# Down-projection of twenty feature tiles as block products: seven products for eight, on halves of the tokens

## The chip, the cores and the metric

One core of one Trainium2 chip. The time is device microseconds of one launch; several launches are run, and their median counts. One further launch is taken by the profiler, and all rows below come from it. Engines: PE is TensorE (PEld its weight loads), DVE VectorE, ACT ScalarE, POOL GpSimd; SP issues the transfers (DMAs).

## The reference, cut to what matters

Two layers run on a prompt of 1024 tokens and on 8 single sample tokens with states of their own; the kernel works on all 1032 token columns at once. A layer is a mixer (a convolution module in the first, sliding-window attention in the second) and then a ConvFFN, with D_MODEL = 1024 and D_FF = 2816:

```
def _conv_ffn(h, hist, w_in, w_dw, b_dw, w_down):
    gu = h @ w_in
    g, u = gu[..., :D_FF], gu[..., D_FF:]
    if hist is None:
        hist = jnp.zeros((h.shape[0], FFN_CONV_WIDTH - 1, D_FF), g.dtype)
    full = jnp.concatenate([hist, g], axis=1)
    gc = _causal_dwconv(full, w_dw, b_dw)
    return (jax.nn.silu(gc) * u) @ w_down, full[:, -(FFN_CONV_WIDTH - 1):]
...
        out, nh = _conv_ffn(h, hist, ffn_w_in[i], ffn_w_dw[i], ffn_b_dw[i], ffn_w_down[i])
        new_ffn.append(nh)
        x = x + out
```

The change is about the product with `w_down`, 2816 features by 1024 outputs. All of it is in float32.

## The kernel before, in words

**Three passes.** A float32 operand is kept as two parts: the hi is a copy of it in the type `fp32r`, the lo is what is left, float32 minus hi. Every product of two operands takes three passes on TensorE: hi by hi, hi by lo, lo by hi (`PASSES`, line 2202). Below, a *copy* is the making of a hi (mostly on ScalarE), a *split* the making of a lo by a subtraction (on VectorE or GpSimd).

**Layout.** Features lie in tiles of 128 on the partitions, the 1032 tokens in the free dimension. X, the running sum, is eight tiles in SBUF that stay there. A ConvFFN has two phases; in the first, D_FF is 22 feature tiles, each of which yields a gate row block, a value row block and from both a *mid tile*, 128 features by 1032 tokens.

**First phase.** The first two feature tiles (`ND`) go through `dense` (L2219): gate and value weights by the normalized X. The other twenty (`FA`) go through `products` (L2263) as *block products*: the weights of a tile in four quarters, the operand in halves of the tokens (`HT` = 516 columns), and seven products (`NU`) of sums of them where a plain multiplication has eight. A product is 24 matmuls of 258 columns; a tile is 7 x 24 = 168. What each engine does for a tile:
- SP loads the four weight quarters (`in_quarter`, L511).
- VectorE makes four weight sums (`first_weight_sums` L1490 and L1494, `last_weight_sums` L1501 and L1504), and with the products in PSUM the gate half (`first_half`: an add at L1433, a multiplication at L1436, then `taps` L1423 and L1425; `second_half`: L1453, L1455), the values' upper half (`upper_half`, L1445), and the mid tile (`values`, L1466 to L1474: two instructions for each half of the tokens).
- ScalarE copies the weights of a product, its *unit* (`unit_hi`, L1877), copies three products from PSUM to SBUF (`copied`, L1895), scales the gate half (`gate_half`, L1884) and applies SiLU (`silu_half`, L1890).
- GpSimd splits each unit (`minus_hi`, L782): seven subtractions of 128x512.
- SP stores the finished mid tile to DRAM (`store_mid`, L539).

The activations' operand sums for these products (`operand_sums`, `last_operand_sum`, copies at L1854) are made once per layer; the last four of them are needed from the second of the first tile's products on.

**Second phase.** `down` (L2311) multiplies the mid tiles, in groups of up to four (`MGROUPS`, six groups), by `w_down`: for each group and each of the eight output tiles m, three passes over the group's tiles in three column ranges of 344:

```
for t in range(hi - lo):
    if m == 0:
        pe.wait_ge(s_mid, l * FT + lo + t + 1)
    for q, (wp, hp) in enumerate(PASSES):
        for c in range(NCH):
            last = matmul(PS[:, 3 * side + c, 0:CH], unit(wp, u)[:, t * P:(t + 1) * P], ...
```

SP reloads the group's mid tiles (`load_mid`, L555) and loads the weights (`down_quarter`); ScalarE copies the mid tiles (`mid_hi`, L1902); VectorE splits them (`mid_lo`, L1510) and adds each output tile from PSUM to X (`x_add`, L1087); GpSimd copies and splits the weights (`down_unit`, L810 and L812). In group 1 TensorE also transposes the gate rows that go out as new state (`gate_rows`, L2342); ScalarE takes them from PSUM (`take_gate_rows`). In the first layer ScalarE's queue issues, between the phases, four transfers from the old states to the new ones (`state_copies`, the *state copies* below). The order on each engine is that in which the code is written; engines wait for one another through counting semaphores.

PSUM has eight banks of 2 KB a partition; a product takes a *slot* of two banks (`z_slot`, `V_SLOT`, `Y_SLOT`), since 516 columns are computed as 2 x 258.

## Time and profile before

| | |
|---|---|
| median of 3 runs | 2362.94 us (2360.22 to 2365.5) |
| profiled execution | 2360.05 us; its span 2358.2 us |
| granted TensorE clock, mean over the span | 0.976 of full speed |
| TensorE busy | 2254.1 us, 96% of the span |
| VectorE busy | 1383.8 us, 59% |
| GpSimd busy | 858.9 us, 36% |
| ScalarE busy | 767.6 us, 33% |
| bytes moved | 181.46 MB, mean 77 GB/s |

A timeline row has the start, the busy time of one or several like instructions in a run, engine, line, operation, output and input by their names, the shape and the count; in brackets, how long the engine had idled and on what it had waited. Names are those of the memory: MG and MF are the mid tiles with their hi and lo parts and their float32, W the units, RAW and WF their float32, WK the work tiles, H, TS, T3H and others the operands.

### The profile page before, as it was taken

How to read it: one execution, taken by the hardware profiler on the slowest of the kernel's cores; microseconds unless marked ns; L12 is line 12 of the kernel's file. 1: busy time of each engine (PE TensorE's matmuls, PEld its weight loads, DVE VectorE, ACT ScalarE, POOL GpSimd, SP SyncE). 2: the span in 40 equal slices, each digit the busy share in tenths (PEclk: the TensorE clock that was granted, in tenths of full speed). 3: DMA queues.
4: the chain of work that ended last, by engine and by line, in shares of the span. 5: the costliest groups of instructions: out<-in, count | busy, mean ns of one | idle time of the engine just before them, and what ended most of it. 6: DMA issues, size and time to landing. Idle time of an engine off the chain costs nothing. (4 is left out here: it accounts for less than half of the span.)

```text
span 2358.2 us, 38985 instructions
## 1 busy us (share of the span) xinstructions
PE 2254.1 (96%) x16034; PEld 2199.6 (93%) x16034; DVE 1383.8 (59%) x1661; ACT 767.6 (33%) x1302; POOL 858.9 (36%) x627
## 2 busy tenths in 40 slices
PE   7999987999999999999999989899899999999998
PEld 6999987999999999999989967799899999999998
DVE  4755656386666666333364589737766666643335
ACT  5111115144444444010030078514444444421003
POOL 2235431324444444333334234332344444433331
PEclk9999997999999999999999989999999999999999
DMA  7323231112222223532122120011222222252222
GB/s 219 72 59 85 73 99 56 45 50 73 82 79 79 79 75 108 181 101 81 52 48 56 37 61 1 19 45 36 77 82 81 77 81 76 71 178 84 81 57 79
DMA packets 226464, 181.46 MB, mean 77 GB/s; under 512 B 16817, under 2 KB 211137, under 8 KB 225951
## 3 DMA queue, kind: packets, MB, share of 16 engines
q1 hardware_dynamic: 219115, 169.73, 24.3%
q10 hardware_dynamic: 7176, 9.27, 1.5%
q8 instruction: 127, 2.08, 0.4%
q14 instruction: 46, 0.38, 0.1%
HBM read 132.67 MB, written 35.57 MB: 71 GB/s over the span
## 5 line engine op out<-in xcount | busy, mean ns | idle before, releaser
L2219 PE MATMUL PS<-H,W 128*128 128x344 f32 x3312 | 536.7, 323 | 8.9 <-DVE H L1049 4.1
L2219 PEld LDWEIGHTS PS<-H,W 128*128 128x128 f32 x3312 | 528.7, 190 | 12.1 <-issue 6.4
L2311 PE MATMUL PS<-MG,W 128*128 128x344 f32 x3168 | 506.0, 322 | 11.9 <-DVE MG L1510 8.2
L2311 PEld LDWEIGHTS PS<-MG,W 128*128 128x128 f32 x3168 | 503.7, 190 | 12.7 <-issue 8.5
L2263 PE MATMUL PS<-H,W 128*128 128x258 f32 x3840 | 477.4, 283 | 4.5 <-POOL W L782 4.5
L2263 PEld LDWEIGHTS PS<-H,W 128*128 128x128 f32 x3840 | 469.4, 190 | 5.1 <-DVE WK L1381 5.1
L1087 DVE TENSOR_TENSOR X<-PS,X 128x1032 f32<-128x1032 f32 (+1 forms) x104 | 128.1, 1232 | 330.8 <-PE PS L2311 292.9
L753 POOL CAST W<-RAW 128x1024 fp32r<-128x1024 f32 x52 | 76.6, 1473 | 513.6 <-issue 226.9
L782 POOL TENSOR_TENSOR W<-WF,W 128x512 fp32r<-128x512 f32 x120 | 160.4, 1340 | 248.3 <-DVE WK L1494 151.3
L2263 PE MATMUL PS<-TS,W 128*128 128x258 f32 x1920 | 241.7, 286 | 7.8 <-ACT WK L1895 7.8
L2263 PEld LDWEIGHTS PS<-TS,W 128*128 128x128 f32 x1920 | 237.9, 193 | 8.1 <-ACT WK L1895 8.1
L782 POOL TENSOR_TENSOR W<-RAW,W 128x512 fp32r<-128x512 f32 x100 | 130.0, 1300 | 210.3 <-ACT W L1877 210.3
L810 POOL CAST W<-RAW 128x512 fp32r<-128x512 f32 (+1 forms) x96 | 58.6, 610 | 335.9 <-PE PS L2311 294.1
L755 POOL TENSOR_TENSOR W<-RAW,W 128x1024 fp32r<-128x1024 f32 x52 | 144.0, 2769 | 4.2
L1433 DVE TENSOR_TENSOR PS<-PS,WK 128x516 f32<-128x516 f32 x40 | 28.2, 704 | 169.2 <-PE PS L2263 169.2
L1902 ACT ACTIVATE MG<-MF 128x1032 fp32r<-128x1032 f32 x44 | 45.6, 1059 | 243.0 <-DMA MF<-mid_spill 242.8
L812 POOL TENSOR_TENSOR W<-RAW,W 128x512 fp32r<-128x512 f32 (+1 forms) x96 | 117.4, 1223 | 7.7
L2474 PE MATMUL PS<-PB,EB 128*128 128x256 f32 x864 | 108.9, 288 | 10.8 <-issue 7.5
L2474 PEld LDWEIGHTS PS<-PB,EB 128*128 128x128 f32 x864 | 107.8, 196 | 11.6 <-issue 8.1
L1877 ACT ACTIVATE W<-WF 128x512 fp32r<-128x512 f32 x120 | 75.8, 632 | 125.8 <-DVE WF L1501 66.1
L2263 PE MATMUL PS<-T3H,W 128*128 128x258 f32 x640 | 109.9, 283 | 0.0
L1423 DVE SCALAR_TENSOR_TENSOR WK<-WK,FPAR 128x516 f32<-128x516 f32 x80 | 61.6, 770 | 81.2 <-ACT WK L1884 81.2
(263 smaller groups left out, 2863.3 us busy)
## 6 DMA issues: line engine op xcount, KB each, us to landing
RAW<-in_ffn_w_in SPq DMA_DIRECT2D x280, 128.0 KB, 2.9
mid_spill<-WK SPq DMA_DIRECT2D x44, 516.0 KB, 2.7
MF<-mid_spill SPq DMA_DIRECT2D x44, 516.0 KB, 6.1
RAW<-in_ffn_w_down SPq DMA_DIRECT2D x160, 128.0 KB, 2.9
RAW<-in_conv_w_pw SPq DMA_DIRECT2D x48, 256.0 KB, 4.1
PB<-GS SPq DMA_DIRECT2D x128, 64.0 KB, 2.0
RAW<-in_attn_w_qkv SPq DMA_DIRECT2D x24, 256.0 KB, 3.8
WK<-in_ffn_w_in SPq DMA_DIRECT2D x40, 128.0 KB, 2.9
```

What stands on the lines that cost most here:

```text
L753: nc.gpsimd.tensor_copy(W[:, slot, 0, :], RAW[:, slot, :]).then_inc(s_hi, hi.up())
L755: nc.gpsimd.tensor_tensor(W[:, slot, 1, :], RAW[:, slot, :], W[:, slot, 0, :].bitcast(F32), ALU.subtract).then_inc(s_w, ready.up())
L782: nc.gpsimd.tensor_tensor(unit(1, n), src, unit(0, n).bitcast(F32), ALU.subtract).then_inc(s_ul, 1)
L810: nc.gpsimd.tensor_copy(unit(0, u)[:, 0:n], raw_quad(q)[:, 0:n]).then_inc(s_uh, 1)
L812: nc.gpsimd.tensor_tensor(unit(1, u)[:, 0:n], raw_quad(q)[:, 0:n], unit(0, u)[:, 0:n].bitcast(F32), ALU.subtract).then_inc(s_ul, 1)
L1087: v.tensor_tensor(x, side(s), x, ALU.add).then_inc(s_pr, pr.up())
L1423: v.scalar_tensor_tensor(t, GB[:, 1 + lo:1 + hi], fpar(f, base + FR_W + 1), t, ALU.mult, ALU.add).then_inc(s_v, own.up())
L1877: F_(unit(0, n), src, ACT.Copy).then_inc(s_uh, 1)
L2219: last = matmul(PS[:, 3 * side + c, 0:CH], W[:, slot, wp, k * P:(k + 1) * P], H[:, hp, k, c * CH:(c + 1) * CH], start=(k == 0 and q == 0), ...
L2263: last = matmul(PS[:, 2 * slot + c, 0:QC], unit(wp, w0)[:, j * P:(j + 1) * P], operand(hp, j)[:, c * QC:(c + 1) * QC], start=(opened and j ...
L2311: last = matmul(PS[:, 3 * side + c, 0:CH], unit(wp, u)[:, t * P:(t + 1) * P], MGR[b][:, t, hp, c * CH:(c + 1) * CH], start=(t == 0 and q = ...
L2474: last = matmul(PS[:, 6 + g % 2, (g // 2) * SPP:(g // 2 + 1) * SPP], EB[:, g % 2, wp, NPH * (NLAG - 1 - j):NPH * (NLAG - j), :].rearrange( ...
```

## The change

It computes the second phase by block products too, for the twenty mid tiles that the first phase's block products yield.

- **Sets.** Four mid tiles make a group of two pairs; five groups (`NG`), and for each group two halves of the outputs: ten *sets* a layer. In a set seven units i are multiplied by column tiles x = 0 and 1: 14 products of 12 matmuls of 258 columns. Their order is `ORDER`, so that the thirteenth product (r = 12, counting from 0) is unit 6 with x = 0. Each takes a slot of two banks. TensorE waits before a product for the unit's split (`s_ul`), in even sets for the operand's split, and for the add to X that frees the slot's banks or must be done before (`s_br`).
- **The two dense tiles** come last: `down(l, m)`, 8 x 18 matmuls of 344 columns, then the gate rows beside them.
- **VectorE** adds every product to X (`add_product`, L1670: 14 a set, half an X tile each, one input in PSUM). It makes the four weight sums of a set (`first_block_sums` behind the twelfth product's add for the next set, `third_block_sum` and `fourth_block_sum` behind the third and the fourth), and most splits of operands (`operand_lo`, L1648): those of the next group, one behind each add from the fifth to the eleventh product (in sets 0 and 1 at other places, in the last two sets none, or the dense tiles' two). Four splits stand ahead of the last `second_half` of the first phase.
- **Pair sums.** Besides the mid tile, of which the even ones now go to X's tile 6 (`EVEN`), VectorE makes three sums or differences of token halves for each pair (`values`, `pair_sums`), into X's tile 7 and a work tile: four subtractions of 128x516 for two tiles. X's tiles 6 and 7 are stored to DRAM ahead of this and loaded again during sets 0 and 1.
- **SP** stores a pair's seven operands (`store_pair`, 4 transfers, 1.85 MB) instead of two mid tiles, loads them per group (`load_operands`, 14 transfers of 264 KB) and the weights (`set_quarter`).
- **GpSimd** splits the seven units of a set (`block_units`, L845), and in sets 0 and 1 five operands, two halves each (`operand_lo`, L869).
- **ScalarE** copies the units (`block_hi`, L2103) and operands (`operand_hi`, L2109); in odd and even sets half a group's operands each.
- **Start of the block products** of the first phase: ScalarE's first `copied` stands ahead of the four copies of the last operand, no longer behind them.
- **Gate rows** move to the end of the second phase.

```diff
+ORDER = [(0, 0), (1, 0), (1, 1), (0, 1)] + [(i, x) for i in range(2, 7) for x in range(2)]
+BEFORE_ON_BANKS = {2: 0, 3: 1, 4: 2, 5: 3, 6: 5}
+BY_POOL = {0: (2, 5, 6), 1: (5, 6)}
...
+            def block_products(l, s):
+                g, before = s // 2, 14 * (l * NSET + s)
+                for r, (i, x) in enumerate(ORDER):
+                    n = UA + NU * s + i
+                    slot = (V_SLOT, Y_SLOT)[x] if i in (0, 2, 4) else (0, 3)[x]
+                    pe.wait_ge(s_ul, l * UL + n + 1)
+                    if i in BEFORE_ON_BANKS:
+                        pe.wait_ge(s_br, before + PLACE[BEFORE_ON_BANKS[i], x] + 1)
...
+                    for j in range(2):
+                        if s % 2 == 0 and (i, x) in ((0, 0), (1, 0), (2, 0), (3, 0), (4, 0), (5, 0), (6, 0)):
+                            split_done(l, g, i, j)
+                        for q, (wp, hp) in enumerate(PASSES):
+                            for c in range(2):
+                                last = matmul(PS[:, 2 * slot + c, 0:QC], unit(wp, n)[:, (2 * j + x) * P:(2 * j + x + 1) * P],
+                                              operand(g, i, j, hp)[:, c * QC:(c + 1) * QC],
...
+                    last.then_inc(s_bd, 1)
...
+                def block_set(s):
+                    for r in range(14):
+                        add_product(s, r)
+                        if r == 2:
+                            third_block_sum(s)
+                        elif r == 3:
+                            fourth_block_sum(s)
+                        elif r == 11:
+                            if s + 1 < NSET:
+                                first_block_sums(s + 1)
+                        elif s == 0 and r == 7:
+                            pair_sums(FT - 1)
+                        elif s + 1 < NSET and r in {0: (0, 1, 4, 5, 12, 13), 1: (4, 5, 6, 7, 8, 9, 10, 12)}.get(s, range(4, 11)):
+                            next_lo()
+                        elif s + 1 == NSET and r in (5, 8):
+                            first_mid_lo(0 if r == 5 else 1)
...
+                def pair_sums(f):
+                    v.tensor_tensor(T13[:, HT:T], MM[:, HT:T], EVEN[:, HT:T], ALU.subtract).then_inc(s_v, own.up())
+                    v.tensor_tensor(T2M, MM[:, HT:T], T13[:, 0:HT], ALU.subtract).then_inc(s_v, own.up())
+                    dve.wait_ge(s_v, own.at())
+                    v.tensor_tensor(EVEN[:, HT:T], MM[:, 0:HT], T2M, ALU.subtract).then_inc(s_tt, 1)
...
+            def store_pair(l, j):
+                sp.wait_ge(s_tt, l * NPAIR + j + 1)
+                for at, src in ((0, MM), (2, T13), (4, EVEN)):
+                    sp.dma_start(MD[j, at:at + 2].rearrange("o p n -> p o n"),
+                                 src.rearrange("p (o n) -> p o n", o=2)).then_inc(s_ps, 16)
+                sp.dma_start(MD[j, 6], T2M).then_inc(s_ps, 16)
...
-                for j in range(KP):
-                    last_operand_hi(j)
                 unit_hi(ND, 2)
                 for f in range(ND, FT):
                     unit_hi(f, 3)
                     copied(f, 0, S1P, z_slot(f), s_p1)
+                    if f == ND:
+                        last_operand_hi(0)
```

ScalarE where the first phase's block products start (L1877 and L2066 copy weights, L1854 and L2043 an operand, L1895 and L2084 the first product). Before:

```order
L1877 ACTIVATE W<-RAW 128x512 [waits dense_done,raw_quarter_loaded0]
L1877 ACTIVATE W<-WF 128x512 [waits weight_sum_ready]
L1854 ACTIVATE H<-HF 128x516 [waits operand_sum_ready] x4
L1877 ACTIVATE W<-WK 128x512 [waits dense_done,weight_sum_ready]
L1877 ACTIVATE W<-RAW 128x512 [waits dense_done,raw_quarter_loaded1]
L1895 ACTIVATE WK<-PS 128x516 [waits product_done]
```

Now:

```order
L2066 ACTIVATE W<-RAW 128x512 [waits dense_done,raw_quarter_loaded0]
L2066 ACTIVATE W<-WF 128x512 [waits weight_sum_ready]
L2066 ACTIVATE W<-WK 128x512 [waits dense_done,weight_sum_ready]
L2066 ACTIVATE W<-RAW 128x512 [waits dense_done,raw_quarter_loaded1]
L2084 ACTIVATE WK<-PS 128x516 [waits product_done]
L2043 ACTIVATE H<-HF 128x516 [waits operand_sum_ready]
```

The four operand copies stood ahead of the copy of the product; now the first stands behind it, and the others further on.

VectorE in the down-projection. Before, at its start (L1510 splits a mid tile, L1466 to L1474 finish the last mid tile, L1087 adds to X):

```order
L1510 TENSOR_TENSOR MG<-MF,MG 128x1032 x2
L1466 TENSOR_TENSOR PS<-PS,WK 128x2x258
L1469 TENSOR_TENSOR WK<-PS,WK 128x516
L1472 TENSOR_TENSOR PS<-PS,WK 128x2x258
L1474 TENSOR_TENSOR WK<-PS,WK 128x516
L1510 TENSOR_TENSOR MG<-MF,MG 128x1032 x2
L1087 TENSOR_TENSOR X<-PS,X 128x1032 x2
L1510 TENSOR_TENSOR MG<-MF,MG 128x1032
```

Now, in a set in the middle (L1625 and L1628 are the set's first weight sums, L1635 and L1643 the third and fourth, L1670 adds a product to X, L1648 splits half an operand of the next group):

```order
L1625 TENSOR_TENSOR WF<-RAW,WK 128x512
L1628 TENSOR_TENSOR WK<-WF,RAW 128x512
L1670 TENSOR_TENSOR X<-PS,X 128x516 x5
L1635 TENSOR_TENSOR WF<-RAW 128x512
L1670 TENSOR_TENSOR X<-PS,X 128x516
L1643 TENSOR_TENSOR WF<-RAW,WK 128x512
L1670 TENSOR_TENSOR X<-PS,X 128x516
L1648 TENSOR_TENSOR OP<-OPF,OP 128x516
L1670 TENSOR_TENSOR X<-PS,X 128x516
L1648 TENSOR_TENSOR T3L<-T3F,T3L 128x516
```

Where VectorE added a whole X tile and then split a mid tile at times, it now adds half a tile for each product, with a weight sum or a split between adds.

GpSimd in the second set (L845 splits a unit, L869 half an operand of the next group), now:

```order
L845 TENSOR_TENSOR W<-WF,W 128x512 [waits weight_unit_hi] x2
L869 TENSOR_TENSOR OP<-OPF,OP 128x516 [waits operand_hi] x2
L845 TENSOR_TENSOR W<-WK,W 128x512 [waits weight_unit_hi]
L869 TENSOR_TENSOR OP<-OPF,OP 128x516 [waits operand_hi] x2
L845 TENSOR_TENSOR W<-RAW,W 128x512 [waits weight_unit_hi] x2
```

Two operands' splits stand around the last unit's (its float32 lies in a work tile here, hence WK); before, GpSimd had copies and splits of weights alone in this phase.

## Rows read from the trace of the kernel before

**Rows 1.** The page's first part: busy time of each engine, share, instructions.

```profile
PE 2254.1 (96%) x16034; PEld 2199.6 (93%) x16034; DVE 1383.8 (59%) x1661; ACT 767.6 (33%) x1302; POOL 858.9 (36%) x627
```

**Rows 2.** Timeline, TensorE, second ConvFFN, from block products into the down-projection.

```profile
2080.83 64.96 PE L2311 MATMUL PS<-MG,W 128*128 128x344 f32 x396 [4.09 <-DVE MG L1510]
...
2170.51 164.14 PE L2311 MATMUL PS<-MG,W 128*128 128x344 f32 x1044
```

**Rows 3.** Timeline, TensorE, the same place in the first ConvFFN.

```profile
941.03 25.34 PE L2311 MATMUL PS<-MG,W 128*128 128x344 f32 x144 [4.10 <-DVE MG L1510]
970.09 41.34 PE L2311 MATMUL PS<-MG,W 128*128 128x344 f32 x252 [3.73 <-POOL W L812]
```

**Rows 4.** Timeline, VectorE, the same instruction of two tiles in succession.

```profile
1703.77 0.70 DVE L1433 TENSOR_TENSOR PS<-PS,WK 128x516 f32<-128x516 f32 x1 [3.95 <-PE PS L2263]
...
1724.01 0.70 DVE L1433 TENSOR_TENSOR PS<-PS,WK 128x516 f32<-128x516 f32 x1 [3.95 <-PE PS L2263]
```

**Rows 5.** Timeline, TensorE, the first products of the first phase, both ConvFFNs.

```profile
535.55 5.24 PE L2263 MATMUL PS<-TS,W 128*128 128x258 f32 x24 [4.64 <-ACT WK L1895]
540.63 3.05 PE L2263 MATMUL PS<-H,W 128*128 128x258 f32 x24
...
1675.97 4.63 PE L2263 MATMUL PS<-TS,W 128*128 128x258 f32 x24 [3.15 <-ACT WK L1895]
1680.43 3.06 PE L2263 MATMUL PS<-H,W 128*128 128x258 f32 x24
```

**Rows 6.** Timeline, TensorE, the first product of the first tile, both ConvFFNs.

```profile
524.89 3.13 PE L2263 MATMUL PS<-H,W 128*128 128x258 f32 x24 [2.27 <-POOL W L782]
...
1665.31 4.35 PE L2263 MATMUL PS<-H,W 128*128 128x258 f32 x24 [2.28 <-POOL W L782]
```

**Rows 7.** Windows after rows 6: PE, PEld, DVE, ACT, POOL, PEclk, DMA, GB/s.

```profile
526.00:528.00 2.00, 2.00 (x19) 2.00 (x19) 1.97 (x2) 0.00 (x0) 0.98 (x1) 1.00 0.65 264
1668.00:1670.00 2.00, 2.00 (x11) 2.00 (x11) 1.97 (x3) 0.63 (x1) 0.00 (x0) 0.50 0.20 81
```

**Rows 8.** Timeline, the second down-projection's splits, alone and beside a GpSimd subtraction.

```profile
2079.46 2.37 DVE L1510 TENSOR_TENSOR MG<-MF,MG 128x1032 fp32r<-128x1032 f32 x2
...
2129.69 1.30 POOL L812 TENSOR_TENSOR W<-RAW,W 128x512 fp32r<-128x512 f32 x1
2130.05 2.03 DVE L1510 TENSOR_TENSOR MG<-MF,MG 128x1032 fp32r<-128x1032 f32 x1
```

**Rows 9.** Timeline, VectorE and GpSimd, a block-product tile of the second ConvFFN.

```profile
1710.36 0.70 DVE L1455 TENSOR_TENSOR WK<-PS,WK 128x516 f32<-128x516 f32 x1
...
1714.85 0.69 DVE L1469 TENSOR_TENSOR WK<-PS,WK 128x516 f32<-128x516 f32 x1
1715.46 0.69 DVE L1472 TENSOR_TENSOR PS<-PS,WK 128x516 f32<-128x516 f32 x1
1715.47 1.30 POOL L782 TENSOR_TENSOR W<-RAW,W 128x512 fp32r<-128x512 f32 x1 [3.12 <-ACT W L1877]
```

**Rows 10.** Timeline, TensorE, ScalarE and VectorE, the next tile's later products.

```profile
1723.81 0.41 PE L2263 MATMUL PS<-T3H,W 128*128 128x258 f32 x2
...
1724.07 0.63 ACT L1877 ACTIVATE W<-RAW 128x512 fp32r<-128x512 f32 x1 [1.83 <-PE PS L2263]
...
1725.55 0.82 ACT L1884 ACTIVATE WK<-WK,FPAR 128x516 f32<-128x516 f32 x1 [0.85 <-DVE WK L1436]
...
1726.71 5.47 PE L2263 MATMUL PS<-H,W 128*128 128x258 f32 x44
...
1727.94 0.70 DVE L1445 TENSOR_TENSOR PS<-PS,WK 128x516 f32<-128x516 f32 x1
```

**Rows 11.** Timeline, ScalarE and GpSimd, loads that land, in both down-projections.

```profile
961.31 1.07 ACT L1902 ACTIVATE MG<-MF 128x1032 fp32r<-128x1032 f32 x1 [18.99 <-DMA MF<-mid_spill]
...
967.22 0.61 POOL L810 CAST W<-RAW 128x512 fp32r<-128x512 f32 x1 [27.76 <-DMA RAW<-in_ffn_w_down]
...
2092.07 1.07 ACT L1902 ACTIVATE MG<-MF 128x1032 fp32r<-128x1032 f32 x1 [0.20 <-DMA MF<-mid_spill]
```

More of the change, by code:

```diff
@@ L557, in gate_rows_out, with load_first_mids @@
+            def load_first_mids(l):
+                for t in range(ND):
+                    sp.dma_start(first_mid(t, 1, True), MDF[t]).then_inc(s_fl[t], 16)
             def gate_rows_out(l):
@@ L607, in ffn @@
+                for v in range(4, KT):
+                    sp.wait_ge(s_ul, l * UL + UA + UB + v - 3)
+                    down_quarter(l, v)
+                if l == 0:
+                    sp.wait_ge(s_bd, 14 * NSET)
+                    sp.dma_start(WK[:, 7:9, 0:T], a["const_rope"].rearrange("p (a n) -> p a n", a=2)).then_inc(s_tab, 16)
                 sp.wait_ge(s_ul, (l + 1) * UL)
@@ new lines, in operand_lo, with block_units @@
+            def operand_lo(l, g, i):
+                for j in range(2):
+                    pool.wait_ge(s_mh, l * (14 * NG + ND) + 14 * g + 2 * i + j + 1)
+                    nc.gpsimd.tensor_tensor(operand(g, i, j, 1), operand(g, i, j, 1, True),
+                                            operand(g, i, j, 0).bitcast(F32), ALU.subtract).then_inc(s_mip, 1)
+            def block_units(l, s):
+                e = FA + s
+                n = NU * e
+                minus_hi(l, e, 0, raw_quad(quad(l, e, 1)[0]))
+                minus_hi(l, e, 1, raw_quad(quad(l, e, 0)[0]))
+                if s == 0:
+                    operand_lo(l, 0, 2)
+                pool.wait_ge(s_us, 4 * (l * LSETS + e) + 2)
+                minus_hi(l, e, 2, unit(1, n + 2, WF))
+                minus_hi(l, e, 3, S2W)
+                minus_hi(l, e, 4, unit(1, n + 4, WF))
+                minus_hi(l, e, 5, unit(1, n + 5, WF))
+                if s < 2:
+                    operand_lo(l, s, 5)
+                minus_hi(l, e, 6, raw_quad(quad(l, e, 3)[0]))
+                if s < 2:
+                    operand_lo(l, s, 6)
@@ L1496, in last_weight_sums @@
                 def last_weight_sums(f):
-                    n, before = NU * (f - ND), 4 * (l * FA + f - ND)
-                    a11, a12, a21 = (raw_of(f, i) for i in range(3))
+                    n, before = NU * (f - ND), 4 * (l * LSETS + f - ND)
+                    a11, a12, a21 = (raw_of(f - ND, i) for i in range(3))
                     dve.wait_ge(s_ud, l * UA + n + 4 - 3)
@@ new lines, in add_product @@
+                def add_product(s, r):
+                    i, x = ORDER[r]
+                    m = 4 * (s % 2) + x + (0 if i in (0, 1, 3, 4) else 2)
+                    half = slice(0, HT) if i in (0, 1, 6) else slice(HT, T)
+                    slot = (V_SLOT, Y_SLOT)[x] if i in (0, 2, 4) else (0, 3)[x]
+                    before = 14 * (l * NSET + s)
+                    if s == 1 and r == 0:
+                        dve.wait_ge(s_xld, 16 * (l + 1))
+                    dve.wait_ge(s_bd, before + r + 1)
+                    other = {(0, 1): (1, 1), (1, 0): (0, 0), (4, 0): (3, 0), (4, 1): (3, 1), (5, 0): (2, 0), (5, 1): (2, 1)}.get((i, x))
+                    if other is not None:
+                        dve.wait_ge(s_br, before + PLACE[other] + 1)
+                    xs = pair_of(X[:, m, half])
+                    v.tensor_tensor(xs, product(slot), xs, ALU.add).then_inc(s_br, 1)
@@ L1522, in ffn @@
                 operand_sums(2)
-                value(1)
+                value(0)
                 operand_sums(3)
@@ L1915, in ffn @@
                 unit_hi(ND, 1)
-                for j in range(KP):
-                    last_operand_hi(j)
                 unit_hi(ND, 2)
@@ L2553, in ffn @@
                     products(l, f)
-                for g in range(len(MGROUPS)):
-                    for m in range(KT):
-                        down(l, g, m)
-                        if g == 1 and m in (2, 4, 6):
-                            gate_rows(l, m // 2 - 1)
+                for s in range(NSET):
+                    block_products(l, s)
+                for m in range(KT):
+                    down(l, m)
+                    if m == 0:
+                        pe.wait_ge(s_br, 14 * NSET * (l + 1))
+                    if m in (0, 1, 5):
+                        gate_rows(l, min(m, 2))
             ffn(0)
```

522 lines of the change are left out of this document (338 added, 184 removed).

## The prediction

> **What bounds the kernel now.** I read the page's busy times first: TensorE is busy for 96% of the span [rows 1], so a microsecond counts only if TensorE issues fewer columns or waits less. Then I read TensorE's timeline through both ConvFFNs. The second one's down-projection starts 4.09 us after the last block product and is then solid: 1044 matmuls of 344 columns in 164.14 us, 157.1 ns each [rows 2]. In the first ConvFFN two waits (4.10 and 3.73 us) stand in the same place [rows 3]. The block products take 20.24 us for a tile's 168 matmuls of 258 columns, 120.5 ns each [rows 4]. Both rates are some 13 ns above columns at 2.4 GHz.
>
> **Term 1, fewer columns.** A layer's down-projection has 1584 matmuls of 344 columns: 248.8 us. It becomes ten sets of 14 products of 12 matmuls (1680 of 258 columns, 202.4 us) and 144 of 344 columns (22.6 us): 225.0. That is 23.8 less per layer, **-47.6 us**. The three batches of gate-row transposes move and stay.
>
> **Term 2, start of the block products.** ScalarE no longer makes four copies of the last operand before it copies the first product out. TensorE waited 4.64 us for that copy in the first layer and 3.15 in the second, and the 24 matmuls after it took 5.24 and 4.63 us where the next 24 took 3.05 [rows 5]. The copy becomes possible while the second product still runs: -(4.64 + 2.19 + 3.15 + 1.57) = **-11.5**.
>
> **Term 3, the old way into the down-projection.** Gone with it are the waits of 4.09, 4.10 and 3.73 us and the slow stretch after each: 144 matmuls in 25.34 us, 252 in 41.34 and 396 in 64.96 [rows 2, 3] are 2.7, 1.7 and 2.7 us more than 157.1 ns each. Together **-19.0**.
>
> **What a set asks of VectorE.** TensorE gives a product every 1.446 us (20.24/14). The thirteenth may start only when the eleventh has been added to X, one product earlier. Its turn comes 17.35 us into a set. VectorE starts 0.20 us after the next product's first matmul (1724.01 after 1723.81 [rows 4, 10]); independent half-tile operations follow each other at 0.61 us and take 0.70 [rows 9]; TensorE goes on 0.13 us after VectorE ends (2080.83, after the first of two operations that took 2.37 from 2079.46, 1.24 each but for an overlap [rows 2, 8]). From the fifth to the eleventh product each add with the split behind it takes 1.22 of 1.446 us: alone, VectorE keeps up, with 0.4 to spare.
>
> But the splits and weight sums have both inputs in SBUF, and such an operation stands still while GpSimd works. The 1.2 us operand split took 2.03 when it began 0.36 after a GpSimd subtraction that ran 1.30, and two met by none took 2.37 [rows 8]; an operation with one input in PSUM runs beside GpSimd at 0.69 [rows 9]. So a meeting costs what is left of the subtraction less 0.14 us: 1.15 from its start, 0.62 where an add runs first (1.29 - 0.53 - 0.14). Five of a set's seven GpSimd subtractions (units 4, 5, 6 and the next set's 0 and 1, each released by a ScalarE copy) fall in that stretch. The Trainium skill speaks against this change here (SBUF — State Buffer, "SBUF: two separate sides"): VectorE with two SBUF inputs and GpSimd hold a port pair as an exclusive lock for the whole instruction, and the other blocks. Taken to the instruction's end, each meeting would cost 0.14 more and the sum below 8 more; the row decides, the trace agrees with the blocking.
>
> **Term 4, sets 0 and 1.** Set 0, per layer:
> - Its first product waits for the last gate half. Before that half VectorE now makes four splits, from 3.85 us before the last product's end (as 1728.64 before 1732.49, two products of 2.89 after 1726.71 [rows 10]). Four at 0.61 to 0.70 and two blocked for about 1.27 each end 1.2 after it; add and multiply take 1.4: wait 2.6.
> - Its third product (bank of slot 3) needs the lower half of the last mid tile. From gate half to that write VectorE took 4.48 us (1711.06 to 1715.54 [rows 9]); two weight sums in between make it 5.8, two products are done after 2.9: wait 2.85.
> - The sixth waits for the fourth's add, queued behind those value products: 1.5. The thirteenth waits for the eleventh's add behind three pair sums that alternate with GpSimd's subtractions (five more than in other sets): 2.15.
>
> Waits of 9.1, and 2.5 for a slow stretch as in term 3. In the first layer the state copies on the same DMA rings now delay set 1's weights (they delayed a mid tile by 18.99 us and a weight by 27.76 [rows 11]): 4 more. Sum 2 x 11.6 + 4 = **+27.2**.
>
> Set 1: GpSimd's queue has two operand splits ahead of the last unit's subtraction, and ScalarE copies those operands only after a unit copy that waits for the tenth product. That is 17.9 us into the set; two subtractions at 1.26, the unit's 1.29, and two blocked by VectorE for 0.6 give 23.0 instead of 17.35: wait 5.7. Two more splits and the next unit 0 follow at 28.0, where the set would have ended at 20.24: 7.8. X tiles 6 and 7 come back late (the stores of the last pair, 1.85 MB, and 1 MB, at 516 KB in 1.27 us [rows 11]): 1. Sum 2 x 8.8 = **+17.6**.
>
> **Term 5, sets 2 to 7.** In an odd set the first split is blocked for 1.15 us and four more for 0.62 each: the eleventh's add ends at 19.07, TensorE goes on at 19.20: wait 1.85. In an even set the first split also waits for ScalarE's copy of the operand, behind the last unit's, to 10.07 and then to 10.44: 19.84, wait 2.5; fourteen operand loads ahead of the next set's weights on SP add 0 to 0.7, I take 0.1. A wait of that size can cost clock: after 2.28 us the granted clock was 0.50 and 24 matmuls took 4.35, after 2.27 us they took 3.13 at 1.00 [rows 6, 7]. I take 1.6 for half of the even sets. Three pairs of sets: 3 x (1.85 + 2.6) + 2.4 = 15.8, both layers **+31.5**. Sets 8 and 9 have no such splits: nothing.
>
> **Small ones.** ScalarE's copy of gate rows stands in the last residual: 0 to 1.6, I take 1. The pair sums (0.7 each, four per two tiles) fit VectorE's 3.95 us of idle time per tile [rows 4], and the spill's stores are hidden unless they delay the next tile's weights, below.
>
> **Sum.** -47.6 - 11.5 - 19.0 + 27.2 + 17.6 + 31.5 + 1 = -0.8 against the profiled execution's 2360.05 (span 2358.2). The median of the runs is 2.9 above that execution; so I say **2362 us**: no change. Within 0.2% (4.7 us) a measurement of this kernel can hardly tell it from none.
>
> **Bounds of the unseen.** No row has such a set. If VectorE and GpSimd never met, terms 5 and part of 4 fall away (-31.5 and -4): 2326. With the clock and the spill below both in full, +14 and +18: 2394. The block product itself is bounded by rows, 120.5 ns measured at equal shape.
>
> **Rivals.**
> - *The clock falls at every wait*, slower. Place: the thirteenth product of each of six sets per layer. It decides once 1.85 us of waiting is enough. For it: 2.28 us was; against it: 2.27 was not [rows 6, 7]. Price 1.6 x 12 less the 4.8 taken: +14: 2376. The Trainium skill (TensorE: Matmul & The Clock Gate, "A second HAM failure mode") tells of groups of matmuls with short idles between them, on a few PSUM banks in turn, where the clock falls again and again: by that rule, this rival; the trace agrees with one wait of rows 6 and not with the other.
> - *The splits slip between the subtractions*, faster. If GpSimd's units come earlier or later than I lay them (ScalarE's copies decide), sets run near 20.24: -20 to -31: 2336. For it: the margins are tenths of a microsecond. Against: five of seven subtractions are released inside the stretch of splits by the code's waits.
> - *The spill starves the first phase*, slower. After every second tile 1.85 MB of stores stand ahead of the next tile's first weights, which ScalarE needs at 1724.07; the upper half's add ends 0.83 us before the product that waits for it (1728.64 against 1729.60 [rows 10]), and ScalarE has 0.85 of idle time. At the rate of rows 11 the weights land 1.5 us later than needed, just inside; each microsecond beyond is one per pair: 9 pairs a layer, +9 to +18: 2375.
>
> **Chances.** Forecast (2354 to 2370) 0.40, of which 0.08 is faster by over 0.2%, 0.19 within, 0.13 slower; clock 0.22; slip 0.26; starved spill 0.12. Faster: 0.08 + 0.26 = 0.34, the same 0.20 with 0.01 of the clock's, slower 0.46. The range reaches from 2340 (most of the slip) to 2386 (clock and spill, not both in full); the forecast's own is 2354 to 2370.
>
> **What would show it.** Right: TensorE's timeline shows sets of 22 to 23 us with one wait, before the thirteenth product, on VectorE's add, VectorE's splits at 1.2 to 1.3 us instead of 0.7, set 1 waiting about 5 us for GpSimd's W, and no wait for ScalarE at the start of the block products. Wrong: sets at 20.3 us (no collision), a granted clock under 0.95 through the sets, or waits of TensorE between tiles of the first phase.

## The result

The changed kernel takes 2457.16 us (median of 4 runs, 2452.07 to 2462.77) where the kernel before takes 2364.22 on the same chip: a ratio of 1.0385, 95% interval 1.0367 to 1.0403. It is 93 us slower; no change was forecast, with a range up to 2386. TensorE is as long busy as before [rows 1] with nearly 100 us more of span. The page's first part:

```profile
span 2454.0 us, 41403 instructions
PE 2250.2 (92%) x16514; PEld 2183.5 (89%) x16514; DVE 1599.6 (65%) x2101; ACT 871.6 (36%) x1542; POOL 932.4 (38%) x627
```

**Where it went.** Windows by stage (stretch, length, then busy time and count of PE, PEld, DVE, ACT, POOL, then granted clock, DMA share, GB/s): first phase and down-projection of the first ConvFFN, then of the second. Before:

```profile
525.00:937.00 412.00, 407.29 (x3360) 406.90 (x3360) 263.69 (x384) 181.88 (x303) 188.66 (x145) 0.99 0.26 82
937.00:1200.30 263.30, 255.52 (x1606) 254.39 (x1606) 109.70 (x83) 33.25 (x33) 85.82 (x92) 0.98 0.33 99
1665.30:2076.80 411.50, 408.27 (x3360) 407.90 (x3360) 264.21 (x384) 181.37 (x303) 187.78 (x145) 0.99 0.26 82
2076.80:2334.70 257.90, 253.82 (x1606) 252.96 (x1606) 110.38 (x85) 38.11 (x39) 81.97 (x90) 0.99 0.27 81
```

After:

```profile
523.00:956.00 433.00, 413.38 (x3360) 410.88 (x3358) 280.23 (x422) 175.98 (x305) 185.58 (x143) 0.98 0.31 96
956.00:1241.00 285.00, 246.61 (x1846) 242.21 (x1846) 203.01 (x266) 89.84 (x149) 125.64 (x95) 0.92 0.40 125
1711.00:2144.10 433.10, 413.80 (x3360) 411.09 (x3359) 277.35 (x422) 175.48 (x305) 185.28 (x142) 0.98 0.30 95
2144.10:2429.50 285.40, 246.04 (x1846) 242.05 (x1846) 202.01 (x266) 95.92 (x156) 120.99 (x94) 0.92 0.34 108
```

The first phase, whose matmuls are the same, grew by 21.0 and 21.6 us, though its start lost less than before. The down-projection, with fewer columns, grew by 21.7 and 27.5, its clock down from 0.98 or 0.99 to 0.92. So there are two places to explain, not one.

**First phase.** TensorE's timeline, two of the waits that come once in two tiles (ten in each layer, 1.1 to 2.8 us; the first of the ten, in the first tile, has another cause, run 11):

```profile
844.48 7.56 PE L2514 MATMUL PS<-H,W 128*128 128x258 f32 x48 [2.74 <-DVE PS L1536]
...
887.92 6.03 PE L2514 MATMUL PS<-H,W 128*128 128x258 f32 x48 [1.18 <-DVE PS L1536]
```

The last product of the tile waits for VectorE's upper half. What VectorE waits for shows in the timeline of all engines (L573 and L575 are the pair's stores, L541 weight loads, L1611 and L1614 the last weight sums):

```profile
875.24 0.69 DVE L1584 TENSOR_TENSOR X<-WK 128x516 f32<-128x516 f32 x1
875.85 0.69 DVE L1611 TENSOR_TENSOR WF<-RAW 128x512 f32<-128x512 f32 x1
875.96 0.37 SPq L573 DMA_DIRECT2D mid_spill<-WK  x1
876.37 1.40 SPq L573 DMA_DIRECT2D mid_spill<-X  x2
...
877.82 1.23 SPq L575 DMA_DIRECT2D mid_spill<-WK  x1
...
879.15 6.06 SPq L541 DMA_DIRECT2D RAW<-in_ffn_w_in  x8
...
883.91 0.63 ACT L2066 ACTIVATE W<-RAW 128x512 fp32r<-128x512 f32 x1 [4.68 <-DMA RAW<-in_ffn_w_in]
...
885.36 1.10 DVE L1514 SCALAR_TENSOR_TENSOR WK<-WK,FPAR 128x516 f32<-128x516 f32 x1 [2.87 <-ACT WK L2073]
...
887.17 0.70 DVE L1536 TENSOR_TENSOR PS<-PS,WK 128x516 f32<-128x516 f32 x1
```

ScalarE stands 4.68 us for the next tile's weight, which was issued behind the four stores; its gate half (L2073) is late behind that, VectorE's taps (L1514) wait for the gate half, and the upper half (L1536) stands behind them.

**Down-projection.** TensorE's timeline, two and a half sets (T3L and T3H are the operands of units 4 and 5 in some groups, and tell where in a set a row stands):

```profile
1115.67 3.05 PE L2574 MATMUL PS<-T3H,W 128*128 128x258 f32 x24
1120.39 18.99 PE L2574 MATMUL PS<-OP,W 128*128 128x258 f32 x156 [1.68 <-DVE X L1670]
1143.53 2.92 PE L2574 MATMUL PS<-OP,W 128*128 128x258 f32 x12 [4.15 <-DVE X L1670]
1147.59 22.65 PE L2574 MATMUL PS<-OP,W 128*128 128x258 f32 x168 [1.14 <-issue]
1171.90 3.36 PE L2574 MATMUL PS<-OP,W 128*128 128x258 f32 x26 [1.66 <-DVE X L1670]
```

In an odd set one wait stands before the thirteenth product, 1.65 to 1.68 us in five of the six and 2.49 in the other. In the even set shown one of 4.15 stands before the twelfth already, another of 1.14 before the thirteenth, and the clock falls between: 12 matmuls take 2.92 us, twice a product's time, and the next 168 take 22.65 instead of 20.24. That is 4.15 + 1.14 + 1.47 + 2.41 = 9.2 us for this set; over the six even sets it is 6.9 to 9.6. Why the add is late there:

```profile
1123.54 3.65 SPq L584 DMA_DIRECT2D OPF<-mid_spill  x8
...
1130.39 6.55 SPq L555 DMA_DIRECT2D RAW<-in_ffn_w_down  x8
...
1140.25 0.63 ACT L2103 ACTIVATE W<-RAW 128x512 fp32r<-128x512 f32 x1 [6.37 <-DMA RAW<-in_ffn_w_down]
1140.79 1.14 ACT L2109 ACTIVATE OP<-OPF 128x516 fp32r<-128x516 f32 x2
...
1141.44 1.34 DVE L1648 TENSOR_TENSOR OP<-OPF,OP 128x516 fp32r<-128x516 f32 x1 [4.61 <-ACT OP L2109]
...
1142.70 0.68 DVE L1670 TENSOR_TENSOR X<-PS,X 128x516 f32<-128x516 f32 x1
```

The operand loads go out from 1123.54; the next set's weights stand behind them from 1130.39 and the one that ScalarE waits for has landed at 1140.25. ScalarE waits 6.37 us for that weight, with an operand's copy next in its queue; VectorE waits 4.61 us for this copy, with the add to X next in its own. So three queues in order pass a late transfer on to an add whose product was long done.

### The profile page after: what moved, and what is told of

It reads as the page before. It is cut to its first block and busy times, and to the rows that moved or that the text cites. A ratio compares the mean times of both kernels' runs of the same rounds, so it can differ in the third digit from the quotient of the medians.

```text
span 2454.0 us, 41403 instructions
## 1 busy us (share of the span) xinstructions
PE 2250.2 (92%) x16514; PEld 2183.5 (89%) x16514; DVE 1599.6 (65%) x2101; ACT 871.6 (36%) x1542; POOL 932.4 (38%) x627
## 5 line engine op out<-in xcount | busy, mean ns | idle before, releaser
L2514 PE MATMUL PS<-H,W 128*128 128x258 f32 x3840 | 492.9, 288 | 41.5 <-DVE PS L1536 36.9
L2574 PE MATMUL PS<-OP,W 128*128 128x258 f32 x2784 | 368.9, 297 | 66.6 <-DVE X L1670 39.5
L2574 PEld LDWEIGHTS PS<-OP,W 128*128 128x128 f32 x2784 | 362.6, 203 | 72.7 <-issue 60.7
L845 POOL TENSOR_TENSOR W<-WF,W 128x512 fp32r<-128x512 f32 x180 | 241.0, 1352 | 466.3 <-ACT W L2103 142.3
L845 POOL TENSOR_TENSOR W<-RAW,W 128x512 fp32r<-128x512 f32 x150 | 205.0, 1368 | 310.7 <-ACT W L2066 255.2
L1670 DVE TENSOR_TENSOR X<-PS,X 128x516 f32<-128x516 f32 x280 | 192.3, 690 | 89.9 <-PE PS L2574 76.3
L1514 DVE SCALAR_TENSOR_TENSOR WK<-WK,FPAR 128x516 f32<-128x516 f32 x80 | 67.5, 844 | 128.7 <-ACT WK L2073 128.7
L845 POOL TENSOR_TENSOR W<-WK,W 128x512 fp32r<-128x512 f32 x90 | 124.0, 1378 | 18.2 <-ACT W L2103 12.4
L1648 DVE TENSOR_TENSOR OP<-OPF,OP 128x516 fp32r<-128x516 f32 x100 | 96.2, 966 | 48.9 <-ACT OP L2109 48.9
L2066 ACT ACTIVATE W<-WF 128x512 fp32r<-128x512 f32 x120 | 75.5, 629 | 142.8 <-DVE WF L1611 118.0
L2103 ACT ACTIVATE W<-WF 128x512 fp32r<-128x512 f32 x60 | 35.7, 626 | 209.7 <-DVE WF L1643 129.4
```

What stands on the lines that cost most here:

```text
L845: nc.gpsimd.tensor_tensor(unit(1, n), src, unit(0, n).bitcast(F32), ALU.subtract).then_inc(s_ul, 1)
L1514: v.scalar_tensor_tensor(t, GB[:, 1 + lo:1 + hi], fpar(f, base + FR_W + 1), t, ALU.mult, ALU.add).then_inc(s_v, own.up())
L1648: v.tensor_tensor(operand(g, i, j, 1), operand(g, i, j, 1, True), operand(g, i, j, 0).bitcast(F32), ALU.subtract).then_inc(s_mid, 1)
L1670: v.tensor_tensor(xs, product(slot), xs, ALU.add).then_inc(s_br, 1)
L2066: F_(unit(0, n), src, ACT.Copy).then_inc(s_uh, 1)
L2103: F_(unit(0, n), src, ACT.Copy).then_inc(s_uh, 1)
```

## The experiments

The changed kernel is the base, except where said. *Queue theory*: SP issues bulk transfers ahead of weights that are needed soon, in both phases. *Lock theory*: VectorE's two-input SBUF operations blocked by GpSimd, as in the prediction, but more of it. *Pair sums*: the added subtractions push back the weight sums. The kernel before, run beside each batch of experiments, had medians of 2366 to 2369 us, so a difference of under 5 us between batches says little.

**1. Stores behind the weights.**

```diff
                         set_quarter(l, e + 1, 1)
+                        if e > 0 and e % 2 == 0:
+                            store_pair(l, e // 2 - 1)
...
-                    elif e < FA and e % 2 == 1:
-                        store_pair(l, e // 2)
```

> Only SP's order changes: a pair's four stores (1.85 MB) are issued behind three of the four weight quarters of the tile after next, not ahead of them. In the changed kernel TensorE waits 1.1 to 2.8 us, ten times a layer, before a tile's last product, and each time the chain goes back to ScalarE waiting 4 to 5 us for a weight quarter. Queue theory (the stores stand ahead of the weights): nine of the ten waits go in each layer, with the slow stretches behind five of them: 40 to 50 us faster than the changed kernel, about 2410. Rival, pair sums (VectorE's three subtractions push the weight sums back by 2 us, and with them the moment at which a weight buffer comes free): a wait of over 1 us stays at each of these places, less than 15 us gained.

2406.48 us, 50.7 less than the changed kernel. In each layer nine of the ten waits are gone; that of the first tile (1.64 us) stays.

**2. Pair sums behind the weight sums.** `pair_sums(f - 1)` stands behind `last_weight_sums(f)` on VectorE.

> Only VectorE's order changes: the three pair sums stand behind the next tile's last two weight sums, no longer ahead of them; SP's order is as in the changed kernel, stores ahead of weights. Rival, pair sums: the weight sums are back in their place, the waits go, 25 to 50 us faster than the changed kernel. Queue theory: SP now waits for the pair sums even longer before it comes to the weights; the waits grow by 1 to 2 us each, 10 to 30 us slower than the changed kernel.

2549.53 us, 92 more than the changed kernel. In the first layer the waits of the pairs grew to between 5.1 and 7.7 us, with a slow stretch behind each: the direction of queue theory, at three times the most that was expected of it. Pair sums alone are no cause; that the weights stand behind the stores, which wait for the sums, is.

**3. Operand loads spread.**

```diff
-                            load_operands(l, (e - FA) // 2 + 1, range(7))
...
+                    if s % 2 == 1 and 1 <= s < NSET - 3:
+                        at = 14 * (l * NSET + s)
+                        for i in ((3, 4) if late else (0, 1, 2)):
+                            sp.wait_ge(s_bd, at + max(PLACE[i, 0], PLACE[i, 1]) + 1)
+                            load_operands(l, (s + 3) // 2, (i,))
+                    if s % 2 == 0 and 2 <= s < NSET - 2 and not late:
+                        load_operands(l, s // 2 + 1, (5, 6))
```

> Only SP's order changes, in the second phase: the fourteen operand loads (3.7 MB) of a group are no longer issued in one block at the start of an even set, ahead of the next set's weights. Ten of them go out in the odd set before, each as soon as its buffer is free, and four behind the weights of the even set. Queue theory for the even sets (ScalarE waits up to 6.7 us for the next set's weight and the operands' copies stand behind it in its queue): the three even sets of a layer fall from 27 to 30 us to 22 or 23 like the odd ones, 35 to 45 us faster than the changed kernel. Lock theory (VectorE's splits blocked by GpSimd, in all sets, more than I took): even sets stay at 27 or more, under 10 us gained.

2425.59 us, 31.6 less. The even sets' wait falls to one of 2.0 to 2.5 us in the first layer, before the thirteenth product (the trace names no releaser, "issue"):

```profile
1136.90 8.36 PE L2585 MATMUL PS<-OP,W 128*128 128x258 f32 x55 [2.48 <-issue]
```

**4. Splits of 8 columns.**

> Leaves out part of the computation: VectorE splits only 8 of 516 columns of each operand, and TensorE multiplies by the hi part twice where it would take the lo of these operands, with the same number of matmuls. All waits and the order stay. Lock theory: the splits are the cause, and sets 2 to 7 all fall to 20 to 21 us: 60 to 72 us faster than the changed kernel. Queue theory: odd sets lose their wait of 1.66 us (about 11 us over both layers), but in even sets VectorE still waits, in its order, for ScalarE's copy behind the late weight; the wait before the thirteenth product stays over 2.5 us there, and the whole gain is 12 to 25 us.

2429.75 us, 27.4 less. The wait of 1.66 us in odd sets is gone (0.62 is left in one), and so is that of 1.14 in five of the six even sets. The even sets keep 2.65 to 4.42; in the first layer:

```profile
1094.98 2.68 PE L2574 MATMUL PS<-T3H,W 128*128 128x258 f32 x12 [4.42 <-DVE X L1670]
...
1118.66 19.05 PE L2574 MATMUL PS<-OP,W 128*128 128x258 f32 x156
1141.30 8.97 PE L2574 MATMUL PS<-OP,W 128*128 128x258 f32 x52 [3.60 <-DVE X L1670]
```

So both theories hold: VectorE's splits make the odd sets late, the late weights the even ones, where the splits come on top (the 1.14 us here, and the 2.0 to 2.8 us that run 3 leaves). The odd sets' waits were some 10 of the 27 us.

**5. Both orders of SP.** Edits 1 and 3.

> Both changes of SP's order at once: stores behind the weights, operand loads spread. The two are in different phases, so queue theory has them add: 2457.2 - 50.7 - 31.6 = 2375, within 4 us. If the operand loads and the stores shared one limit (the rings' bandwidth as a whole), less than the sum would be gained: 2385 or more.

2375.97 us: the two gains add.

**6. GpSimd's order too.** In the second set unit 6 is split ahead of operand 5.

> As the run before, and in the second set GpSimd splits the last unit ahead of an operand that only the third set needs. In the runs so far TensorE waits 5.2 to 5.75 us there for GpSimd's W. Prediction's theory (two operand splits stand ahead of the unit): the wait goes in both layers, 8 to 14 us faster than the run before, 2361 to 2367. Rival (the unit itself is late because its weight or ScalarE's copy is): the wait stays over 3 us, under 5 us gained.

2381.80 us: nothing gained (5.8 more, and the two overlap in their runs, 2368.97 to 2385.13 against 2372.08 to 2385.66). The wait of over 5 us for the unit fell to one of 0.99 for VectorE's add, but the operand splits now stand ahead of the next set's unit 0, wait there for ScalarE's copy, and TensorE waits for that unit:

```profile
995.95 6.37 POOL L880 TENSOR_TENSOR OP<-OPF,OP 128x516 fp32r<-128x516 f32 x4 [7.28 <-ACT OP L2122]
...
1004.05 19.06 PE L2587 MATMUL PS<-OP,W 128*128 128x258 f32 x144 [3.82 <-POOL W L856]
```

**7. ScalarE's order, alone, on the kernel before.** Its `last_operand_hi` calls stand behind `copied(f, 0)`, `copied(f, 1)` and `copied(f, 2)` and VectorE's `last_operand_lo` behind the first `last_weight_sums`, both as in the change.

> The kernel before with one part of the change: at the start of the block products ScalarE copies the first product out ahead of the four copies of the last operand, and VectorE makes the weight sums ahead of that operand's splits. Second term of the prediction: 11.5 us faster than the kernel before. In the changed kernel a wait of 1.70 us stood at this place in the first layer and none in the second, so 9 to 10 us are as likely. Rival: the waits move on to the last operand's splits (the seventh product of the first tile), under 4 us gained.

2360.34 us against 2368.56 for the kernel before: ratio 0.9969, interval 0.9955 to 0.9982, 4 to 11 us less, 7 in the middle. The wait for the first product's copy is gone; in the first layer a smaller one stands two products later, and in both layers a new one before the seventh product, where the rival has it (here the first layer's; 1.64 us in the second):

```profile
547.51 0.51 PE L2269 MATMUL PS<-T3H,W 128*128 128x258 f32 x2 [1.72 <-ACT WK L1896]
...
555.17 6.04 PE L2269 MATMUL PS<-H,W 128*128 128x258 f32 x48 [1.59 <-DVE PS L1445]
```

**8. Splits behind other adds** ("off the meetings" in the expectations). On top of run 6:

```diff
-r in {0: (0, 1, 4, 5, 12, 13), 1: (4, 5, 6, 7, 8, 9, 10, 12)}.get(s, range(4, 11)):
+r in {0: (0, 1, 4, 5, 12, 13), 1: (4, 5, 6, 7, 8, 9, 10, 12), 2: (12, 13), 8: (0, 1, 4, 5, 6)}.get(s, (0, 1, 4, 5, 6, 12, 13)):
```

> As the run with GpSimd's order, and VectorE's seven splits of a set stand behind the adds of the thirteenth and fourteenth product and of the first, second, fifth, sixth and seventh of the next set, no longer behind the fifth to the eleventh; copies, loads and their number stay. With queues in order, the waits before the thirteenth product are 1.66 us in odd sets and 2.0 to 2.6 in even ones, with a slow stretch behind the latter. Lock theory (the splits that meet GpSimd's subtractions make the eleventh add late): these waits fall under 0.5 us, sets 2 to 7 take 20.2 to 20.8 us, 18 to 30 us faster than the run before: 2334 to 2347, faster than the kernel before. Rival (VectorE as a whole is too slow in a set, 14 adds, 7 splits and 4 sums): the wait moves to another product, under 8 us gained.

2346.11 us, 35.7 less than run 6, more than expected, and 0.9911 of the kernel before (0.9886 to 0.9936). No wait over 0.4 us is left in sets 2 to 7 once the first of them has begun; 432 matmuls run on at 125.5 ns, the clock's recovery at their start included:

```profile
1002.61 54.23 PE L2587 MATMUL PS<-OP,W 128*128 128x258 f32 x432 [2.58 <-POOL W L856]
```

The waits went, but not because the meetings did. Four of a set's seven splits still meet a subtraction and take 1.04 to 1.48 us; a split took 1.00 us in the mean where it had taken 1.04 in the changed kernel:

```profile
1044.75 1.48 DVE L1661 TENSOR_TENSOR OP<-OPF,OP 128x516 fp32r<-128x516 f32 x1
...
1045.78 1.60 POOL L856 TENSOR_TENSOR W<-WK,W 128x512 fp32r<-128x512 f32 x1
...
1046.76 1.18 DVE L1661 TENSOR_TENSOR T3L<-T3F,T3L 128x516 fp32r<-128x516 f32 x1
```

What changed is their place: no split stands behind the eighth to the twelfth add any more, so VectorE has caught up when TensorE needs the eleventh.

**9. Second set mended.** `if s == 1 and r == 4:` for `r == 0` at the wait for X's tiles; GpSimd's two splits in the third set.

> As the run with the splits off the meetings, with two edits in the second set. VectorE waits for X's tiles 6 and 7 only at the fifth product's add, the first that needs them (it stands 4.82 us at the first add now, and TensorE 2.7 to 2.9 us and 0.93 us behind it). GpSimd's two operand splits for the third set's units 5 and 6 stand in the third set, behind the splits of units 0 to 3; now the next set's unit 0 stands behind them (waits of 1.95 and 2.58 us). Theory (both waits are a matter of order): 3.7 + 4.5 us and one slow stretch of 1.5 us in each layer, 16 to 20 us faster than the run before: 2326 to 2331. Rival: X's tiles have not landed by the fifth add either, or the unit's weight is late of itself: under 10 us gained.

2340.88 us, 5 less, which is hardly more than the noise: the rival's size. Both waits went, and a new one came, at the twelfth product of this set. ScalarE waits 7.50 us for the third set's weight there:

```profile
2112.67 0.63 ACT L2117 ACTIVATE W<-RAW 128x512 fp32r<-128x512 f32 x1 [7.50 <-DMA RAW<-in_ffn_w_down]
```

**10. An eighth of the stores ahead.** This asks what in the stores delays the weights.

```diff
-                        store_pair(l, e // 2)
+                        store_part(l, e // 2, slice(0, 64))
...
                         set_quarter(l, e + 1, 1)
+                        if e > 0 and e % 2 == 0:
+                            store_part(l, e // 2 - 1, slice(64, HT))
```

> The changed kernel, with each of a pair's four stores cut in two: 64 of 516 columns (an eighth of the bytes) in the old place ahead of the weights, the rest behind three weight quarters. VectorE's pair sums and the four issues of SP ahead of the weights are as in the changed kernel, only their bytes are not. If the bytes on the rings make the weights late: the waits before the last product of every other tile go, 45 to 52 us faster than the changed kernel, as with whole stores behind the weights. If the pair sums and SP's issues (2.8 us from the first store to the first weight) make them late: the waits stay over 0.8 us, under 20 us gained.

2407.72 us, 49.4 less, as with whole stores behind the weights. ScalarE still waits for the weight, but only as long as its slack allows:

```profile
874.07 0.63 ACT L2073 ACTIVATE W<-RAW 128x512 fp32r<-128x512 f32 x1 [2.33 <-DMA RAW<-in_ffn_w_in]
```

So it is the bytes. Sums, issues and an eighth of the bytes together make that copy 0.5 us late (3.66 us after the product ahead of it began, 870.41; in an undisturbed tile of the changed kernel 3.15, from 857.65 to 860.80). The other bytes make it 2.4 us later still: there it is 6.02, from 877.89 to 883.91. Half of the 2.4 is SP's, which issues more slowly behind whole stores: the first weight goes out 3.19 us after the first store (875.96 to 879.15), here 2.00 (868.48 to 870.48). The other half is the way from that issue to the copy, 4.76 us against 3.59 here:

```profile
868.48 0.37 SPq L573 DMA_DIRECT2D mid_spill<-WK  x1
...
870.48 3.94 SPq L541 DMA_DIRECT2D RAW<-in_ffn_w_in  x6
```

**11. X's store behind too.** The store of X's two tiles and of the second dense tile behind the second tile's weights, on top of run 9.

> As the run with the second set mended, and the store of X's tiles 6 and 7 (1 MB) and of the second dense tile stand behind the second block-product tile's weights. A wait of 1.6 us stood in every run in the first tile or the one after, before the last product. Theory (the same as for the pairs' stores): it goes, 3 us faster in both layers. Rival (it comes from the first tile's longer work on VectorE, which in that tile also splits the last operand): it stays. A difference of 3 us is at the edge of what is measured; the wait's row decides.

2342.11 us, no change; the wait of 1.61 us stays. The rival holds as far as it says that these stores are not the cause. Run 7 says more: its trace has the same wait (1.59 and 1.64 us) without any pairs or stores of X, and the kernel before has none over 0.6 us before that product. So the wait comes with the new order at the start of the block products; whether VectorE's moved splits or ScalarE's moved copies make it was not taken apart.

**12. Second set's loads behind the weights.** `load_operands(l, 1, range(3, 7))` behind three of the second set's four `set_quarter` calls, on top of run 9.

> As the run with the second set mended, which gained 5 us where 16 to 20 were expected: there ScalarE waits 7.5 us in the second set for the third set's weight, and TensorE 5.3 to 6.15 us and 1.19 us at the thirteenth and fourteenth product. SP issues that weight behind the reload of X's two tiles and eight operand loads (3.1 MB). Now the eight operand loads stand behind the weights. Queue theory: ScalarE's wait for the weight falls to 4 us or less, TensorE's to 3 us or less, 4 to 8 us faster than the run before: 2333 to 2337. Rival (the weight waits for its buffer, not behind the loads): no change.

2326.20 us, ratio to the kernel before 0.9840 (0.9820 to 0.9859). It is 14.7 less than run 9 by the medians and 12 by the two ratios (0.9840 and 0.9890), more than the 4 to 8 expected. ScalarE's wait for the weight falls from 8.34 to 3.17 us in the first layer and from 7.50 to 1.76 in the second. TensorE's waits are 1.01 and 2.41 us in the first layer (they stand before the twelfth and thirteenth product, not one further as the expectation has it), and 2.88 in the second. The mean clock is 0.979, against 0.971 in run 9, so part of the gain is clock; how much is open. This is the fastest version of the study, 39.6 us below the kernel before. Its windows by stage and a run of products without a wait:

```profile
525.00:934.00 409.00, 405.30 (x3360) 404.67 (x3359) 275.63 (x422) 176.53 (x305) 184.91 (x143) 1.00 0.32 101
934.00:1177.00 243.00, 233.18 (x1845) 230.10 (x1846) 198.96 (x266) 90.01 (x149) 127.45 (x95) 0.99 0.47 148
1641.40:2050.50 409.10, 407.25 (x3360) 406.41 (x3360) 274.96 (x422) 176.11 (x306) 183.87 (x142) 1.00 0.32 101
2050.50:2297.00 246.50, 234.00 (x1846) 231.41 (x1846) 199.38 (x266) 95.86 (x155) 123.56 (x94) 0.98 0.40 124
```

```profile
983.84 57.24 PE L2588 MATMUL PS<-OP,W 128*128 128x258 f32 x456 [2.41 <-DVE X L1684]
```

## Why the prediction was wrong

It missed by 95 us. Two terms failed, both on what stands ahead of a weight in SP's queue.

**The spill was costed at nothing.** The prediction says its stores "are hidden unless they delay the next tile's weights", and names the place as its third rival, at 0.12 and +9 to +18. The mechanism is right to the row: ScalarE's copy, the upper half, the last product. The size failed in one step: "at the rate of rows 11 the weights land 1.5 us later than needed, just inside". The copy was 2.87 us later (6.02 against 3.15). Less the slack that the prediction read, 0.83 and 0.85, that leaves 1.19, and TensorE waited 1.18. The rate of rows 11 is the spacing of two landings in a busy queue, 516 KB in 1.27 us or 416 GB/s. That spacing holds neither SP's issues nor the way to the landing: 1.85 MB of stores and the first weight quarter (0.26 MB) took 7.95 us from the first issue (875.96 to 883.91), some 265 GB/s. The pair sums' delay of the weight sums, which the text did not count, is at most 0.5 of the 2.87 (run 10). The waits of the nine pairs add up to 33.6 us over both layers; with the slow stretches behind them run 1 gave 50.7 back, 2.8 us a pair, where the rival had 0.5 to 1.

**The operand loads were costed at 0.1.** The text says that "fourteen operand loads ahead of the next set's weights on SP add 0 to 0.7" and takes 0.1, with no working for either. It left out that the weights land after 3.7 MB, that ScalarE's copy of that weight stands ahead of the operand's copy, and VectorE's split ahead of the add. 3.7 MB and three weight quarters took 16.7 us (1123.54 to 1140.25), again some 265 GB/s. An even set lost 6.9 to 9.6 us, where the prediction has 2.6 of waiting and 0.8 of clock; run 3 gave 31.6 back.

Point by point, the rest:
- *Term 1* (columns): right. 156 matmuls of 258 columns take 18.99 us, 121.7 ns each, against 120.5 forecast [rows 4].
- *Term 2* (start, -11.5): right in kind, too large. 7 us were measured by itself (run 7), since part of the waiting moves on, to the fifth and the seventh product of the first tile: 1.72 and 1.59 us in the first layer, 0.20 and 1.64 in the second.
- *Term 3* (old transition): the waits are gone.
- *Term 4*, set 0: waits of 2.04 and 2.85, 1.24 and 2.74, 1.26 (in the first layer only), and 1.36 and 1.32, against 2.6, 2.85, 1.5 and 2.15 forecast. Second set: 5.75 and 5.16 for GpSimd's unit against 5.7; X's tiles cost 2.9 and 0.9 instead of 1, and the further wait for the next unit did not come as long as the first one stood. Run 6 brought it out. The 4 us for the state copies did not come: the second set's waits are 9.6 us in the first layer and 8.8 in the second. In the profile these copies run in queue q10 and SP's transfers in q1, not on the same rings as the prediction says.
- *Term 5*, odd sets: 1.65 to 1.68 (once 2.49) against 1.85, at the product forecast. Even sets, once the loads are out of the way: 2.0 to 2.8 against 2.5 (runs 3 and 5). That the splits ahead of the eleventh add are the cause is shown by leaving them out (run 4) and by moving them (run 8). That GpSimd is what makes them long is read from the rows; no run took its subtractions away. Four of them were long here, not five, and the first of these had waited 0.49 us for ScalarE's copy besides. The splits themselves, in an odd set:

```profile
1109.33 3.04 POOL L845 TENSOR_TENSOR W<-WF,W 128x512 fp32r<-128x512 f32 x2 [5.91 <-ACT W L2103]
...
1111.31 1.62 DVE L1648 TENSOR_TENSOR OP<-OPF,OP 128x516 fp32r<-128x516 f32 x1 [0.49 <-ACT OP L2109]
1112.34 1.75 POOL L845 TENSOR_TENSOR W<-WK,W 128x512 fp32r<-128x512 f32 x1
...
1118.96 0.68 DVE L1648 TENSOR_TENSOR OP<-OPF,OP 128x516 fp32r<-128x516 f32 x1
```

  A split that starts beside a GpSimd subtraction takes 1.1 to 1.6 us in the changed kernel, one that meets none 0.68.
- *Rival on the clock*: it decided where the wait was long. After 1.68 us the granted clock was 1.00; after 4.15 and the 1.14 behind it, it was 0.50, the lower of its two levels (1.2 GHz):

```profile
1120.50:1122.50 2.00, 2.00 (x17) 2.00 (x18) 1.97 (x4) 0.35 (x1) 0.00 (x0) 1.00 0.00 0
...
1147.60:1149.60 2.00, 2.00 (x9) 2.00 (x10) 1.97 (x4) 0.21 (x1) 0.00 (x0) 0.50 0.00 0
```

  Between the two it went either way: of the changed kernel's ten waits of 1.8 to 2.8 us in the first phases and in sets 2 to 7, eight had a slow stretch behind them and two had none.

With the two terms put in, the prediction's sum is -0.8 + 51 + 32 = 82 above 2360.05, and 2445 with the 2.9 between execution and median; term 2 came out 4.5 smaller, which makes 2450. The rest, some 7 us, would be clock lost behind waits and waits at the end of the down-projection (2.50 us for an add to X in the second layer), which no run took apart.

## What to carry to other kernels

Before a bulk transfer is added to a queue, look for the small urgent one that will be issued behind it, and price the bulk from its first issue to the landing behind it, at a rate seen in such a block, not at the spacing of two landings. Then follow the late arrival through every in-order queue: what stands behind the copy that waits, and what behind that. Moving splits on VectorE and GpSimd, three groups of SP's transfers and one wait, with no work taken out, turned a change that cost 3.9% into one that gains 1.6%.

## What the runs showed of the hardware

- From the first issue of a block on SP to the landing of the weight needed behind it, the bytes went at some 265 GB/s, stores (1.85 MB and a weight quarter of 0.26 MB in 7.95 us) as well as loads (3.7 MB and three quarters in 16.7 us), where one load of 516 KB behind another had come at 416. The profile's windows over these two stretches have 290 and 286 GB/s, with the DMA engines busy for 0.88 and 0.92 of the time. The first weight transfer behind a block landed about when the block ended: 0.2 us after the last store, and 1.0 us before the last load. The Trainium skill has the order (DMA: Bandwidth & Descriptors, "Queues, rings and completion order": each DMA engine takes its descriptors in ring order, though a later one may finish first), and the traces agree. The same page of the Trainium skill has a limit for a core's traffic with HBM ("Specifications"), about 358 GB/s, which lies above these blocks and below that one load, so no run here shows it as a limit.
- VectorE and GpSimd hold each other up both ways: GpSimd's subtraction in row 1112.34 took 1.75 us instead of 1.29, with one of VectorE's splits under way. The Trainium skill says so (SBUF — State Buffer, "SBUF: two separate sides": whichever starts first keeps the port pair and the other blocks), and the trace agrees.
